# Block inversion over four quarters of the array, and attention values as the stationary operand, in a one-core hybrid decoder layer

**Profiler page.** How to read it: one execution, slowest core, us unless ns; L and a number is a source line. 1 busy time by engine, 2 the same in 40 slices (tenths; PEclk the granted TensorE clock), 3 DMA queues, 4 the chain that set the end, 5 groups by cost and what they waited for, 6 DMA issues and landing times.

```text
span 1875.7 us, 28964 instructions
## 1 busy us (share of the span) xinstructions
PE 1856.1 (99%) x10706; PEld 1530.5 (82%) x10706; DVE 1091.2 (58%) x1470; ACT 879.8 (47%) x1352; POOL 114.5 (6%) x82
## 2 busy tenths in 40 slices
PE   7999999999999999999999999999999999999998
PEld 6888878788788888888888888888888888888886
DVE  5466686677767566665555555555544455554544
ACT  5454364454554465555444445444433344444443
POOL 0022041040040000000000000000000000000010
PEclk9999999999999999999999999999999999999999
DMA  6543443443443544444656656565555555555554
GB/s 249 169 163 119 132 139 114 136 135 113 139 131 126 172 147 147 152 137 146 191 200 202 198 197 204 188 190 181 189 191 192 195 189 186 189 182 189 193 196 138
DMA packets 88018, 316.37 MB, mean 169 GB/s; under 512 B 9712, under 2 KB 10224, under 8 KB 87792
## 3 DMA queue, kind: packets, MB, share of 16 engines
q1 hardware_dynamic: 87056, 312.65, 50.6%
q0 software_dynamic: 576, 2.10, 0.4%
q10 hardware_dynamic: 288, 0.18, 0.0%
HBM read 312.79 MB, written 2.10 MB: 168 GB/s over the span
## 4 chain that ended last, share of the span: by engine, by line
PE 90%; issue 8%; DVE 1%; POOL 0%; DMA 0%; ACT 0%; POOLq 0%; SPq 0%; DVEq 0%; ACTq 0%
PE acc L305 27%; PE acc L307 27%; PE acc L306 26%; PE J L385 3%; PE J L362 2%; PE J L538 1%; PE J L350 1%; PE J L495 0%; PE J L398 0%; PE J L486 0%; PE J L528 0%; PE J L527 0%; PE J L552 0%; PE J L551 0%; PE J L503 0%
## 5 line engine op out<-in xcount | busy, mean ns | idle before, releaser
L1099 DVE TENSOR_TENSOR w_lo<-raw,w_hi 128x1024 fp32r<-128x1024 f32 x584 | 716.2, 1231 | 534.6 <-ACT w_hi L730 532.9
L730 ACT ACTIVATE w_hi<-raw 128x1024 fp32r<-128x1024 f32 x584 | 617.7, 1061 | 676.8 <-PE acc L307 674.8
L305 PE MATMUL acc<-w_hi,hT_hi 128*128 128x512 f32 x1440 | 579.8, 403 | 5.4 <-DVE hT_lo L1117 4.4
L307 PE MATMUL acc<-w_hi,hT_lo 128*128 128x512 f32 x1440 | 563.0, 391 | 0.0
L306 PE MATMUL acc<-w_lo,hT_hi 128*128 128x512 f32 x1440 | 562.7, 391 | 0.0
L305 PEld LDWEIGHTS acc<-w_hi,hT_hi 128*128 128x128 f32 x1440 | 271.0, 188 | 67.6 <-issue 5.5
L307 PEld LDWEIGHTS acc<-w_hi,hT_lo 128*128 128x128 f32 x1440 | 270.9, 188 | 57.7
L306 PEld LDWEIGHTS acc<-w_lo,hT_hi 128*128 128x128 f32 x1440 | 271.4, 188 | 52.0 <-issue 1.0
L305 PE MATMUL acc<-w_hi,act_hi 128*128 128x512 f32 x512 | 199.4, 390 | 0.0
L307 PE MATMUL acc<-w_hi,act_lo 128*128 128x512 f32 x512 | 199.3, 389 | 0.0
L306 PE MATMUL acc<-w_lo,act_hi 128*128 128x512 f32 x512 | 199.3, 389 | 0.0
(11 more groups left out here) (227 smaller groups left out, 1455.5 us busy)
## 6 DMA issues: line engine op xcount, KB each, us to landing
raw<-weights SPq DMA_DIRECT2D x584, 512.0 KB, 3.4
xres<-x SPq DMA_DIRECT2D x4, 512.0 KB, 7.5
xres<-x POOLq DMA_DIRECT2D x4, 512.0 KB, 5.6
y<-nat SPq DMA_DIRECT2D x8, 256.0 KB, 3.1
fgain_sb<-fgain SPq DMA_DIRECT2D x1, 1024.0 KB, 5.3
masks_sb<-masks SPq DMA_DIRECT2D x1, 640.0 KB, 10.8
zs<-w_ba SPq DMA_DIRECT2D x1, 256.0 KB, 9.4
dist_sb<-dist SPq DMA_DIRECT2D x1, 192.0 KB, 3.3
```

What stands on the lines that cost most here:

```text
L305: mm(o, aT_hi[:, kt, tok], w_hi[:, c % RING, w], start=first, stop=False)
L307: return mm(o, aT_lo[:, kt, tok], w_hi[:, c % RING, w], start=False, stop=last)
L730: A(w_hi[:, slot], raw[:, slot], ACT.Copy).then_inc(hi_ready, 1)
L1099: tt(w_lo[:, slot], raw[:, slot], w_hi[:, slot].bitcast(F32), ALU.subtract).then_inc(lo_ready, 1)
```

**Starting point.**

- time, median of 3 runs: 1877.95 us (1877.65 to 1877.95)
- time of the profiled execution: 1877.83 us
- its span, first to last instruction: 1875.7 us
- PE busy: 1856.1 us, 99%
- DVE / ACT / POOL busy: 1091.2 / 879.8 / 114.5 us
- mean granted TensorE clock: 0.999
- DMA: 316.37 MB, 169 GB/s

**Computes.**

```python
h = rms_norm(x, norm1_g[l])
proj = h @ w_in[l]                                   # q, k, v, z, gates, attention q, k, v
# gated delta rule, 16 heads of 128, chunks of 64 tokens
a_low = jnp.where(strict, jnp.einsum("bhnid,bhnjd->bhnij", k_beta, k) * gamma, 0.0)
sol = lax.linalg.triangular_solve(a_low + jnp.eye(CHUNK, dtype=f32), rhs,
                                  left_side=True, lower=True, unit_diagonal=True)
# sliding-window attention, 32 query heads of 64, 4 key/value heads
p = jnp.exp(scores - m)
probs = (p / (p.sum(axis=-1, keepdims=True) + jnp.exp(sink - m))).astype(v.dtype)
o = jnp.einsum("bnkgqs,bnskd->bnqkgd", probs, vb)
x = x + (g_gdn * y_gdn + g_swa * y_swa) @ w_out[l]
x = x + jnp.square(jax.nn.relu(rms_norm(x, norm2_g[l]) @ w_ff_up[l])) @ w_ff_down[l]
```

**Modification.** Inversion. In a unit of an odd head (`b = 1`), the matrices V and U are kept in the other half of the partitions. `per_chunk` becomes `spread`: even units use the two quarters as before and write one bank, odd units read one half of the partitions and write the other half in another bank, so four quarters of the array occur in turn. The 32 products of the U burst become `both`: 8 products of odd X in the two new quarters alternate with 8 of even U in the two old ones; then 8 of odd U, then a wait of PE for its own semaphore `x_odd`, then 8 of even X, all in the old quarters. U moves from `mats` to `uq`, a view of `zs`, so ACT's tanh of z (`ACT_Z`, 35 before, 41 after) comes behind the inversion. DVE forms odd U by two half-height operations, and the last level writes `solve` by four operations of 64x256 in place of two of 64x512; ACT's copy at `ACT_QT` is split in the same way.

Attention. The values become the stationary operand (64 columns), the probabilities move (128 columns), and the two heads of a pair write the two halves of the partitions. The product comes out turned, so the eight transposes of `oS` go, and ACT and DVE write `os_hi` and `os_lo` pair by pair. The division by the row sum moves ahead of the transposes of the probabilities: a new place on DVE, `PNORM`, with four multiplications of `prob`, for which `PTURN` now waits (`prob_done`).

The tables are set anew. On PE the distance from a V burst to its U burst is 3, 2, 2, 6, 3 steps (before 3, 2, 1, 6, 2), from a U burst to the next V burst 1, 3, 4, 4 (before 1, 3, 4, 3), and from the last U burst to `PE_QT` 6 (before 5).

The diff, cut to its core:

```diff
-PE_INV_V = (46, 50, 55, 60, 69)
-PE_INV_U = (49, 52, 56, 66, 71)
...
+PE_INV_V = (46, 50, 55, 61, 71)
+PE_INV_U = (49, 52, 57, 67, 74)
...
-SCORE, EXPS, PTURN, PV = (4, 10, 16, 22), (6, 12, 18, 24), (10, 16, 22, 27), (16, 22, 27, 30)
+SCORE, EXPS, PNORM = (4, 11, 17, 23), (6, 13, 19, 25), (9, 15, 21, 26)
+PTURN, PV = (11, 17, 23, 29), (17, 23, 29, 31)
...
-                oS = sb("oS", [P, NT, NB], where=swa)
...
+        uq = zs2[:, 0:U * C].rearrange("p (u c) -> p u c", u=U)
...
-            def per_chunk(bank, lhs, rhs, done):
-                for u in range(U):
+            def rows(half):
+                return slice(half * C, half * C + C)
+
+            def spread(even, odd, lhs, rhs, done):
+
+                for a in range(U // 2):
+                    for b, bank in enumerate((even, odd)):
+                        for ck in range(2):
+                            r, to = rows(ck), rows(ck ^ b)
+                            ins = mm(J[to, bank, a * C:(a + 1) * C], lhs[r, 2 * a + b], rhs[r, 2 * a + b],
+                                     start=True, stop=True)
+                ins.then_inc(done, 1)
+
+            def both(n, done):
+
+                def x_part(u, ck):
+                    r, at = rows(ck), rows(ck ^ (u % 2))
+                    return mm(J[r, 1, u * C:(u + 1) * C], uq[at, u], mats[at, M_V, u], start=True, stop=True)
+
+                def u_part(u, ck):
+                    at = rows(ck ^ (u % 2))
+                    return mm(J[at, 0, u * C:(u + 1) * C], mats[at, M_V, u], uq[at, u], start=True, stop=True)
+                for a in range(U // 2):
                     for ck in range(2):
-                        r = slice(ck * C, ck * C + C)
-                        ins = mm(J[r, bank, u * C:(u + 1) * C], lhs[r, u], rhs[r, u], start=True, stop=True)
-                if done is not None:
-                    ins.then_inc(done, 1)
+                        ins = x_part(2 * a + 1, ck)
+                    for ck in range(2):
+                        u_part(2 * a, ck)
+                ins.then_inc(x_odd, 1)
+                for a in range(U // 2):
+                    for ck in range(2):
+                        u_part(2 * a + 1, ck)
+
+                pe.wait_ge(x_odd, n)
+                pe.sem_inc(step_begun, 1)
+                for a in range(U // 2):
+                    for ck in range(2):
+                        ins = x_part(2 * a, ck)
+                ins.then_inc(done, 1)
...
-                        per_chunk(0, mat(M_B0 + lv % 2), mat(M_X), vpass)
+                        spread(0, 1, mat(M_B0 + lv % 2), mat(M_X), vpass)
...
-                        per_chunk(1, mat(M_U), mat(M_V), None)
-                        per_chunk(0, mat(M_V), mat(M_U), zpass)
+                        both(LEVELS * g + (lv + 1), zpass)
...
-                    per_chunk(3, mat(M_X), mat(M_KQ), qt_done)
+                    spread(3, 2, mat(M_X), mat(M_KQ), qt_done)
...
-                            pe.wait_ge(oS_done, PAIRS * j + i)
-                        for pb in range(2):
-                            o = J[:, pb, 3 * P:4 * P]
-                            mm(o[:, 0:C], probT[:, pb, 0:P], vfix[:, 0], start=True, stop=True)
-                            mm(o[:, C:P], probT[:, pb, P:2 * P], vfix[:, 0], start=True, stop=False)
-                            ins = mm(o[:, C:P], probT[:, pb, 2 * P:3 * P], vfix[:, 1], start=False, stop=True)
+                            pe.wait_ge(os_lo_done, PAIRS * j + i)
+                        for t in range(NT):
+                            for s in range(t + 1):
+                                for pb in range(2):
+                                    ins = mm(J[pb * C:(pb + 1) * C, t, 3 * P:4 * P], vfix[:, s],
+                                             probT[:, pb, (t + s) * P:(t + s + 1) * P], start=(s == 0), stop=(s == t))
...
-                        pe.wait_ge(exps_done, PAIRS * j + (i + 1))
+                        pe.wait_ge(prob_done, PAIRS * j + (i + 1))
...
-                if h == 31:
-                    pe.wait_ge(oS_done, PAIRS * (j + 1))
-                    turn_group(oS, 0, oS_T)
...
-                        A(mat(M_V), J[:, 0].rearrange("p (u c) -> p u c", u=U), ACT.Copy).then_inc(vcopy, 1)
+                        A(mat(M_V).rearrange("p (a b) c -> p b a c", b=2),
+                          J[:, 0:2, 0:U * C // 2].rearrange("p b (a c) -> p b a c", c=C), ACT.Copy).then_inc(vcopy, 1)
...
+                        if i or not isinstance(j, int):
+                            act.wait_ge(pv_done, PAIRS * j + i)
...
+                for i in range(PAIRS):
+                    if h == PV[i]:
+                        act.wait_ge(pv_done, PAIRS * j + (i + 1))
+
+                        act.wait_ge(bias_done, PAIRS * j + min(i + 3, PAIRS))
+                        A(os_hi[:, bass.ds(PAIRS * j + i, 1), :].rearrange("p a (t q) -> p (a t) q", t=NT),
+                          J[:, 0:2, 3 * P:4 * P], ACT.Copy).then_inc(os_hi_done, 1)
...
-                    tt(mat(M_U), kk, mat(M_U), ALU.mult).then_inc(xu_link, 1)
+                    tt(uq[:, 0::2], kk[:, 0::2], mats[:, M_U, 0::2], ALU.mult)
+                    for r, to in halves():
+                        ins = tt(uq[to, 1::2], kk[r, 1::2], mats[r, M_U, 1::2], ALU.mult)
+                    ins.then_inc(xu_link, 1)
...
-                            tt(mat(M_U), mat(M_U), z, ALU.subtract).then_inc(inv_done, 1)
+                            tt(uq, uq, z, ALU.subtract).then_inc(inv_done, 1)
...
-                    if h == PV[i]:
-                        dve.wait_ge(pv_done, PAIRS * j + (i + 1))
+                    if h == PNORM[i]:
+                        dve.wait_ge(exps_done, PAIRS * j + (i + 1))
                         tt(lsum[:, pair], lsum[:, pair], esink[:, pair], ALU.add).then_inc(l_link, 1)
                         dve.wait_ge(l_link, j * HQ + (2 * i + 1))
                         V.reciprocal(lsum[:, pair], lsum[:, pair]).then_inc(l_link, 1)
                         dve.wait_ge(l_link, j * HQ + (2 * i + 2))
-                        tt(oS[:, :, 2 * i * C:(2 * i + 2) * C].rearrange("p t (s c) -> p s t c", s=2),
-                           J[:, 0:2, 3 * P:4 * P].rearrange("p s (t c) -> p s t c", t=NT),
-                           lsum[:, pair].unsqueeze(3).broadcast_to([P, 2, NT, C]), ALU.mult).then_inc(oS_done, 1)
-                if h == 31:
-                    dve.wait_ge(os_hi_done, j + 1)
-                    for b in range(2):
-                        ins = tt(os_lo[:, bass.ds(j * 4 + 2 * b, 2), :], J[:, b].rearrange("p (a t) -> p a t", a=2),
-                                 os_hi[:, bass.ds(j * 4 + 2 * b, 2), :].bitcast(F32), ALU.subtract)
-                    ins.then_inc(os_lo_done, 1)
+                        for pb in range(2):
+                            for t, keys in ((0, slice(0, P)), (1, slice(P, 3 * P))):
+                                ins = ts(prob[:, pb, keys], prob[:, pb, keys], lsum[:, 2 * i + pb, t:t + 1], None, ALU.mult)
+                        ins.then_inc(prob_done, 1)
+                    if h == PV[i]:
+                        dve.wait_ge(os_hi_done, PAIRS * j + (i + 1))
+                        hi, lo = (o[:, bass.ds(PAIRS * j + i, 1), :].rearrange("p a (t q) -> p (a t) q", t=NT)
+                                  for o in (os_hi, os_lo))
+                        tt(lo, J[:, 0:2, 3 * P:4 * P], hi.bitcast(F32), ALU.subtract).then_inc(os_lo_done, 1)
```

More of the change, by code:

```diff
@@ L664, in _ @@
                        turn_pair(1, j - 1, merged, 4 + j) if j else None)
-                output(c0 + CPO, 0, os_hi, os_lo, [(merged, j + 4), (os_lo_done, 4)])
+                output(c0 + CPO, 0, os_hi, os_lo, [(merged, j + 4), (os_lo_done, 4 * PAIRS)])
             for i in range(4):
@@ L833, in gdn_step @@
                     act.wait_ge(conv_tap, 9 * g + 9)
-                    A(zs[:], cT[:], ACT.Tanh, scale=0.5).then_inc(tanh_done, 1)
+                    A(vbT, cT[:], ACT.Tanh, scale=0.5).then_inc(tanh_done, 1)
                 for lv in range(LEVELS):
@@ L846, in gdn_step @@
                     act.wait_ge(qt_done, g + 1)
-                    for ck in range(2):
-                        r = slice(ck * C, ck * C + C)
-                        ins = A(solve[r, :, 1 - ck], J[r, 3].rearrange("p (u c) -> p u c", u=U), ACT.Copy)
+                    for b, bank in enumerate((3, 2)):
+                        for ck in range(2):
+                            r, at = halves()[ck][0], halves()[ck ^ b][0]
+                            ins = A(solve[r, b::2, 1 - ck], J[at, bank, 0:U * C // 2].rearrange("p (a c) -> p a c", c=C),
+                                    ACT.Copy)
                     ins.then_inc(qt_copied, 1)
@@ L1177, in gdn_step @@
                     tt(mat(M_X), mat(M_X), over(eye64, U), ALU.add)
-                    tt(mat(M_U), mat(M_U), over(eye64, U), ALU.add).then_inc(u0_ready, 1)
+                    tt(uq, uq, over(eye64, U), ALU.add).then_inc(u0_ready, 1)
                 for s in (1, 2, 3):
```

(2 more changed lines are left out.)

51 lines of the change are left out of this document (24 added, 27 removed).

**Outcome.** The edit saved 1.5% of the run time.

The changed kernel takes 1849.8 us (median of 4 runs, 1849.2 to 1850.5); the kernel before, run beside it, 1877.95 us. The ratio is 0.9851, 95% interval 0.9833 to 0.9868. The forecast was 1850 us.

What follows compares the result with a forecast made beforehand. PE, busy 1856.1 of 1875.7 us, was taken as the bound. Savings of 11.2 + 9.3 + 4.8 + 3.5 = 28.8 us off 1877.83 gave 1849.0, plus 1 us: 1850 us, range 1846 to 1867.

Steps and rivals of the forecast that it cites:

- the 1 us that was added: Added to the summed 1849.0 us for less tight starts of four streams and a tenth here and there in new waits.
- V bursts and the last product: Inversion: 4 blocks a quarter instead of 8 saves 0.465 us each, 24 times, 11.2 us; bounds 0 and 0.465.
- the pace is explained by the columns alone: Inversion bursts: 64 columns moving through a quarter set 0.058 us a record, so the upper end of the saving was taken.
- U bursts: Inversion, `both`: old quarters get 12 blocks instead of 16, saving 0.465 us, 20 times, 9.3 us; `x_odd` wait taken as 0.
- Value product: Attention: 1.344 us becomes 1.05 with two column halves side by side, saving 0.30, 16 times, 4.8 us.
- Transposes of oS: Attention: the transposes, 0.884 us, 4 times, go: 3.5 us saved.
- New order on DVE in the attention stage: Division before `PTURN`: done 6.2 to 8.3 us after the score, covered by 0.9 us or more; taken as 0.
- Tables and the odd halves: New step tables and half-height operations: tightest weight split keeps 0.33 us, taken as nothing; other operations 2 us at worst.
- Two streams: Rival: the array takes two records at a time, so only 8.3 us go: 1869.5 us; chance 0.13.
- The drain: Rival: each change of quarter in `spread` and `both`, 328 in all, costs time; 1907 us at 0.115 each; chance 0.05.
- The queue rival: Rival: the queue feeding the array limits four streams; at 0.022 us a record half of 20.5 us is won, 1859.
- between: Rival case, 1854 to 1866 us, chance 0.12: queue limit, late attention divisions or a drained wait in `both`.

Runs made afterwards that it cites:

- grouped: Changed kernel with all even blocks ahead of all odd ones in `spread`, and the value product one head after the other; one run, 1861.0 us.
- wait_bare: Changed kernel with the eight odd U blocks moved behind the wait for `x_odd` instead of ahead of it; one run, 1857.0 us.
- edge1: Changed kernel with DVE's output scale of a group (`DVE_OSCALE`) set back to 59 from 61; 1849.35 us.
- late62: Changed kernel with DVE's output scale (`DVE_OSCALE`) one step later, 62 instead of 61; one run, 1871.9 us.
- pairs: Changed kernel with two even heads, then two odd, in turn, and the value product's two heads in another order; one run, 1852.3 us.

**Why the prediction was right.**

**What bounds the kernel.** Right. The bursts got 29.2 us shorter and the kernel 28.1. The nearness of 1850 to 1849.8 is in part luck: the value product gave 0.6 us more and the queries' transposes 0.8 us that no term had, the inversion 0.5 us less, the turns of the loop and one burst took 2.5 us, and the 1 us that was added stood for something else.

**V bursts and the last product.** Forecast 0.465 us less each; measured 1.282 - 0.829 = 0.453, so 10.9 us of 11.2. The four streams and their starts are as forecast. grouped shows that this had a condition that the prediction did not name: it argued that two kinds of sharing existed side by side and that no other limit showed, and said nothing of the order of the program. Had `spread` and the value product been issued in the grouped order, the same argument would have given the same 1850, and the kernel would have taken 1861. For `spread` the number was right; the reason was incomplete.

Its step "the pace is explained by the columns alone" is not shown either, as far as it means the columns that move. The value product of the kernel before moves 64 columns over 128 columns of weights, and its records start every 0.112 us, not every 0.058. So 64 moving columns do not by themselves give the 0.058; in the inversion the weights have 64 columns too, and no run here tells the two apart.

Within a burst the records did not start in the order of the program: in grouped, record 17 began at 294 ns while six ahead of it began at 340 or later.

**U bursts.** Forecast 0.465, measured 2.219 - 1.762 = 0.457: 9.1 us of 9.3. The wait is hidden, as said; wait_bare measures what the cover is worth, 0.369 us a burst, near the 0.344 that was given as its bound.

**Value product.** Forecast 0.30, measured 0.34 alone and 0.33 in the chain with its transposes and scores (3.012 to 2.680): 5.4 us of 4.8. The small size error is the fixed part: 1.006 less six records at 0.109 (the pace of this burst, 0.269 to 0.378 us) is 0.35, which is what I had; the records are quicker than the 0.117 that I took from L486. The fixed part is paid in the new shape alone: before, 12 records at 0.112 us are the whole 1.344.

**Transposes of oS.** 4 x 0.884 = 3.5 us, and gone.

**New order on DVE in the attention stage.** No wait appeared, but the cover was thinner than worked out. The last of the four multiplications ended 8.6 to 9.05 us behind the score, not 6.2 to 8.3, and 0.54 to 0.59 us ahead of the transposes in all 16 pairs (here at 688.53 and 689.10). The step that failed is "at most one weight split in progress": two splits lay ahead of it (as the order under "The change" has them), the second waiting for ScalarE:

```profile
685.97 1.23 DVE L1135 TENSOR_TENSOR w_lo<-raw,w_hi 128x1024 fp32r<-128x1024 f32 x1 [1.81 <-ACT w_hi L758]
687.12 0.15 DVE L1357 TENSOR_TENSOR lsum<-lsum,esink 128x4 f32<-128x4 f32 x1
687.30 0.18 DVE L1359 RECIPROCAL lsum<-lsum 128x4 f32<-128x4 f32 x1
687.52 1.01 DVE L1363 TENSOR_SCALAR prob<-prob,lsum 128x128 f32<-128x128 f32 x4
```

**Tables and the odd halves.** The tightest split had 0.33 us left by the forecast; it ends at 542.61 and PE uses it at 542.96: 0.35 us, and 0.35 or 0.36 in each of the four groups. A second one, two chunks earlier, came as near in the last group by the new tables: 0.39 us, where it had 2.88. What the tables did cost stood nowhere in the sum by name: 1.8 us at the turns of the loop, of which 1.3 by the scaling's new place (0.65 twice, edge1) and 0.5 by a longer branch, and 0.7 us at one burst of L430, the one that waits for `kq`. The 1 us added for new waits was for "a tenth here and there", and its size was nearly right for another reason.

**The rivals.** Two streams fell with the first four starts, at 0, 6, 13 and 20 ns. In the kernel before, the first two of a burst began 7 ns apart for L385 (diagonal quarters) and L398 (the same rows) and 13 ns for L551 (the same columns), their records 0.22, 0.23 and 0.32 us long in the mean; the third came at 107, 107 and 213 ns, and in no burst did three records begin within less than 57 ns. The drain fell likewise: 328 changes of quarter within bursts at 0.457 and 0.453 us of saving leave nothing for them. The queue rival fell for this order of the program, at 0.0146 us a record; grouped, where by the reading above a limit on what is handed out decides, came to 1861, inside the 1854 to 1866 of "between".

**What to carry to other kernels.**

Small float32 products on quarters of the array ran side by side where their order in the program dealt them out in turn (a V burst 0.829 us, and 1.107 in grouped): read the starts of a burst in the trace and keep the distance between products of one quarter short. A semaphore that TensorE raised for itself showed no gap with eight independent blocks between the raise and the wait, and cost 0.37 us with none (wait_bare). When a table is planned anew, check each release against the sequencer too, above all at the turn of the window loop, where a branch of 3.3 to 4.3 us met 2.8 us of work handed out, since that stretch has no row of work in the profile. And a wait of PE can cost more than its length, by the clock behind it (late62: 14.1 us of waits, 22.1 us of time, the clock at 0.50 for 17 us).

**What was not expected of the hardware.**

- Four records of 64x64 on the four quarters started within 20 ns, the next four 107 ns after the first, and then four every 58 ns: one each 14.6 ns (V burst of the changed kernel).
- An order dependence, as read from the starts: up to three records of a quarter that had not begun let later products pass; the fourth held up all. It fits the starts of grouped and pairs (294, 275 and 282 ns); other shapes were not tried.
- A line that ran empty inside a burst showed a longer step again (pairs): 160 in place of 109 ns (half the columns), 93 in place of 58 (quarters); at the start of a burst these steps were 160 and 107.
- TensorE's own semaphore, raised and awaited with nothing in between, cost 0.37 us (wait_bare).
- The taken branch of the window loop on TensorE took 3.3 to 4.3 us, those of two shorter loops 0.21 to 0.23. What had been handed out lasted 2.81 us (before and edge1, both turns), and each of the two turns so cost at least 0.67 us (0.90 less a step) in any version. Why this branch is long, and differs from run to run, stays open.
- Four waits of PE, three of 3.8 us and one of 2.5, were each followed by 3.4 to 6.8 us at a granted clock of 0.50 (late62).
